# Attention scores of two heads on the two halves of TensorE's rows, with one unpadded copy of the keys

## The diff under test

The keys of both heads are stored once, unpadded, and copied out of PSUM by one instruction on 128 partitions instead of two on 64. A score matmul takes 64 rows: keys and queries of the first head from partitions 0 to 63, those of the second from 64 to 127. Within a key block the two heads follow each other, so the matmuls alternate between the two halves of the rows, each into its head's bank. Both heads' scores now wait together, for the second head's exponential of the step before. The zeroing of the padded halves goes away, and the wait for the ones beside the values moves from the scores to the weighted sums.

```diff
-        C_kt = [at(17728, "C_kt0", [128, 2, SEQ], BF16), at(101696, "C_kt1", [128, 2, SEQ], BF16)]
+        C_kt = [at(17728, "C_kt0", [128, SEQ], BF16), at(101696, "C_kt1", [128, SEQ], BF16)]
...
                 if i:
-                    e.wait_ge(c_zero, 3)
                     for j in range(3):
                         e.wait_ge(FB[0][f"s_x{j}_out"], 16 * NM)
-                e.memset(C_kt[i][0:64, 1, :], 0.0).then_inc(c_zero, 1)
-                e.wait_ge(c_zero, 3 * i + 1)
-                e.memset(C_kt[i][64:128, 0, :], 0.0).then_inc(c_zero, 1)
-                e.wait_ge(c_zero, 3 * i + 2)
-                e.memset(C_vp[i][:, :, 64:128], 1.0).then_inc(c_zero, 1)
+                e.memset(C_vp[i][:, :, 64:128], 1.0).then_inc(c_one, 1)
...
-                    if gi < 2:
-                        e.wait_ge(c_zero, 3 * gi + 3)
...
-                for hh in range(2):
-                    bk = score_bank(gi, kp, hh)
-                    back = 2 if gi == 11 and kp >= 2 else 1
-                    u = 32 * gi + 2 * (kp - back) + hh
-                    if u >= 0 and not (gi == 11 and kp == 1):
-                        e.wait_ge(c_e, u + 1)
-                    o = 0
-                    for kb in (2 * kp, 2 * kp + 1):
-                        lo, hi, c0 = BL[g][kb]
-                        n = hi - lo
-                        mm = e.matmul(bk[:, o:o + n], lhsT=C_kt[s][:, hh, 128 * kb:128 * (kb + 1)], rhs=C_qt[s][:, lo:hi], start=True, stop=True)
-                        o += n
-                    mm.then_inc(c_s, 1)
+                back = 2 if gi == 11 and kp >= 2 else 1
+                u = 32 * gi + 2 * (kp - back) + 1
+                if u >= 1 and not (gi == 11 and kp == 1):
+                    e.wait_ge(c_e, u + 1)
+                o = 0
+                for kb in (2 * kp, 2 * kp + 1):
+                    lo, hi, c0 = BL[g][kb]
+                    n = hi - lo
+                    for hh in range(2):
+                        hs = slice(64 * hh, 64 * hh + 64)
+                        mm = e.matmul(score_bank(gi, kp, hh)[:, o:o + n], lhsT=C_kt[s][hs, 128 * kb:128 * (kb + 1)], rhs=C_qt[s][hs, lo:hi],
+                                      start=True, stop=True)
+                        if kb == 2 * kp + 1:
+                            mm.then_inc(c_s, 1)
+                    o += n
...
             def pv(gi, kp):
                 p, g = head_group(gi)
                 if kp == 0:
                     e.wait_ge(c_v, 8 * gi + 8)
+                    if gi < 2:
+                        e.wait_ge(c_one, gi + 1)
...
-                for hh in range(2):
-                    o = C_kt[gi % 2][hh * 64:(hh + 1) * 64, hh, :].rearrange("p (r l) -> p r l", r=d)
-                    s_ = proj_bank(gi, i)[hh * 64:(hh + 1) * 64, :].rearrange("p (l r) -> p r l", r=d)
-                    op = e.tensor_copy(out=o[:, :, lw * n:lw * (n + 1)], in_=s_)
-                op.then_inc(c_k, 1)
+                o = C_kt[gi % 2][:, :].rearrange("p (r l) -> p r l", r=d)
+                s_ = proj_bank(gi, i)[:, :].rearrange("p (l r) -> p r l", r=d)
+                e.tensor_copy(out=o[:, :, lw * n:lw * (n + 1)], in_=s_).then_inc(c_k, 1)
```

More of the change, by code:

```diff
@@ L185, in build_program @@
         c_w = [sem("C_w0_in"), sem("C_w1_in")]
-        c_bias, c_zero, c_eb, c_m = sem("C_bias_in"), sem("C_zero"), sem("C_eb"), sem("C_m")
+        c_bias, c_one, c_eb, c_m = sem("C_bias_in"), sem("C_one"), sem("C_eb"), sem("C_m")
         c_ebo, c_ebi = sem("C_eb_out"), sem("C_eb_in")
@@ L534, in pool @@
                 if i:
-                    e.wait_ge(c_zero, 3)
                     for j in range(3):
                         e.wait_ge(FB[0][f"s_x{j}_out"], 16 * NM)
-                e.memset(C_kt[i][0:64, 1, :], 0.0).then_inc(c_zero, 1)
-                e.wait_ge(c_zero, 3 * i + 1)
-                e.memset(C_kt[i][64:128, 0, :], 0.0).then_inc(c_zero, 1)
-                e.wait_ge(c_zero, 3 * i + 2)
-                e.memset(C_vp[i][:, :, 64:128], 1.0).then_inc(c_zero, 1)
+                e.memset(C_vp[i][:, :, 64:128], 1.0).then_inc(c_one, 1)
             e.wait_ge(c_ebi, 16)
-            e.wait_ge(c_zero, 6)
+            e.wait_ge(c_one, 2)
             for gi in range(12):
```

## What the kernel has to compute

```python
HEAD_DIM = 64; N_GROUPS = 3; HEADS_PER_GROUP = 8; SEQ = 4096; D_MODEL = 1024
def dilated_attention(xn, w_qkv, w_out, rel_bias):
    qkv = (xn @ w_qkv).reshape(B_, S_, 3, N_GROUPS, HEADS_PER_GROUP, HEAD_DIM)
    q = qkv[:, :, 0] * (HEAD_DIM ** -0.5)
    ...
        for g in range(N_GROUPS):
            ...
            s = jnp.einsum("bqhd,bqkhd->bhqk", qg, kg,
                           preferred_element_type=jnp.float32) + biases[g]
            s = jnp.where(valid[None, None], s, NEG_INF)
            m = jnp.max(s, axis=-1, keepdims=True)
            e = jnp.exp(s - m)
            den = jnp.sum(e, axis=-1)
            o = jnp.einsum("bhqk,bqkhd->bqhd", e, vg.astype(jnp.float32))
            outs.append(o / jnp.transpose(den, (0, 2, 1))[..., None])
            lses.append(m[..., 0] + jnp.log(den))
        alpha = jax.nn.softmax(jnp.stack(lses), axis=0)
        o = jnp.einsum("gbhq,gbqhd->bqhd", alpha, jnp.stack(outs))
    ...
    return o @ w_out
```

## Baseline

| what | value |
|---|---|
| time, median of 3 runs | 3378.37 us (3377.11 to 3538.61) |
| profiled execution, span on the slowest core (its own time) | 3353.6 us |
| spans of the 8 cores in it | 3324.5 to 3353.6 us |
| TensorE, matmuls busy | 3115.6 us, 93% of the span |
| VectorE busy | 1776.1 us, 53% |
| ScalarE busy | 1161.1 us, 35% |
| GpSimd busy | 512.2 us, 15% |
| first to last start of a score matmul | 1549.8 to 2219.6 us |

### Its profile

How to read it: one execution, slowest core, us unless ns; L and a number is a source line. 1 busy time by engine, 2 the same in 40 slices (tenths; PEclk the granted TensorE clock), 3 DMA queues, 4 the chain that set the end, 5 groups by cost and what they waited for, 6 DMA issues and landing times.

```text
span 3353.6 us, 53406 instructions; the slowest of 8 cores (3324.5 to 3353.6 us)
## 1 busy us (share of the span) xinstructions
PE 3115.6 (93%) x18637; PEld 1690.0 (50%) x18736; DVE 1776.1 (53%) x2722; ACT 1161.1 (35%) x1709; POOL 512.2 (15%) x627
## 2 busy tenths in 40 slices
PE   4999999999989999999999999956599999999997
PEld 1444444555444545556767676622255545554553
DVE  2656676661566167525555555546466167518632
ACT  1332323440433054313454545442344044314411
POOL 1000000001000000004666666640000000000000
PEclk9999999999999999999999999967899999999998
DMA  9999651599999235423000000039633223313413
GB/s 200 148 140 123 125 135 60 111 191 145 140 193 189 98 89 140 137 57 93 21 23 21 24 21 23 2 121 309 205 110 118 98 76 120 129 66 93 124 53 85
DMA packets 328946, 365.06 MB, mean 109 GB/s; under 512 B 42480, under 2 KB 306800, under 8 KB 325232
## 3 DMA queue, kind: packets, MB, share of 16 engines
q1 hardware_dynamic: 206688, 289.80, 31.4%
q0 software_dynamic: 112640, 55.05, 15.4%
q10 hardware_dynamic: 9360, 16.78, 2.1%
HBM read 319.85 MB, written 140.34 MB: 137 GB/s over the span
## 4 chain that ended last, share of the span: by engine, by line
PE 83%; DMA 8%; SPq 3%; DVE 3%; issue 2%; ACT 1%; POOL 1%; another core or an unknown queue 0%; DVEq 0%; POOLq 0%; ACTq 0%
PE bank L697 18%; PE bank L677 17%; PE bank L683 17%; PE bank L755 8%; PE bank L613 8%; PE bank L762 5%; DMA A_x<-xT 3%; PE bank L627 2%; PE bank L814 2%; PE bank L790 2%; DMA x_d<-D_x 2%; DMA F_w<-wb_up 2%; DMA A_wci<-conv_in 1%; SPq L447 1%; PE bank L641 1%
## 5 line engine op out<-in xcount | busy, mean ns | idle before, releaser
L677 PE MATMUL bank<-F_xn,F_w 128*128 128x458 bf16 (+2 forms) x3168 | 682.1, 359 | 30.9 <-DMA F_xn<-hn_d 16.0
L683 PE MATMUL bank<-F_xn,F_w 128*128 128x456 bf16 (+2 forms) x3168 | 677.3, 357 | 3.1 <-DVE F_a L1197 3.0
L697 PE MATMUL bank<-F_a,F_wd 128*128 128x456 bf16 (+2 forms) x3168 | 611.0, 355 | 0.0
L677 PEld LDWEIGHTS bank<-F_xn,F_w 128*128 128x128 bf16 x3168 | 310.7, 98 | 337.4 <-issue 40.2
L683 PEld LDWEIGHTS bank<-F_xn,F_w 128*128 128x128 bf16 x3168 | 309.8, 98 | 308.7 <-issue 10.5
L697 PEld LDWEIGHTS bank<-F_a,F_wd 128*128 128x128 bf16 x3168 | 308.7, 97 | 300.4
L962 ACT ACTIVATE F_t<-F_t 128x456 f32<-128x456 f32 (+2 forms) x396 | 230.7, 583 | 650.4 <-DVE F_t L1208 650.2
L1197 DVE TENSOR_TENSOR F_a<-bank,F_t 128x456 bf16<-128x456 f32 (+2 forms) x396 | 250.5, 633 | 276.7 <-ACT F_t L962 275.8
L613 PE MATMUL bank<-A_xn,A_wci 128*128 128x457 bf16 (+1 forms) x1728 | 348.6, 361 | 33.5 <-DMA A_wci<-conv_in 20.0
L1235 DVE TENSOR_TENSOR F_x<-bank,F_x 128x456 f32<-128x456 f32 x144 | 91.0, 632 | 509.2 <-PE bank L697 509.2
L755 PE MATMUL bank<-C_hn,C_w 128*128 128x512 bf16 x1445 | 341.4, 379 | 5.5 <-DVE C_kt L1277 0.8
(11 more groups left out here) (80 smaller groups left out, 2230.2 us busy)
## 6 DMA issues: line engine op xcount, KB each, us to landing
F_w<-wb_up SPq DMA_DIRECT2D x66, 1024.0 KB, 6.0
F_wd<-wb_dn SPq DMA_DIRECT2D x24, 1408.0 KB, 6.5
wb_up<-ffn_up POOLq DMA_DIRECT2D x4, 5632.0 KB, 96.4
F_x<-x_d SPq DMA_DIRECT2D x12, 1824.0 KB, 10.8
D_x<-x_d SPq DMA_DIRECT2D x8, 2048.0 KB, 14.8
x_d<-D_x SPq DMA_DIRECT2D x8, 2048.0 KB, 15.9
A_x<-xT SPq DMA_DIRECT2D x8, 1828.0 KB, 33.7
x_d<-A_x ACTq DMA_DIRECT2D x8, 1820.0 KB, 18.2
```

The lines of the kernel that those rows point to most:

```text
L677: mm = e.matmul(bank[cu % 2][:, 0:n + 2], lhsT=w[:, c, q * 128:(q + 1) * 128], rhs=b["xn"][:, c, m0:m0 + n + 2], start=(c == 0), stop=(c = ...
L683: mm = e.matmul(bank[2 + cu % 2][:, 0:n], lhsT=w[:, c, (2 + q) * 128:(3 + q) * 128], rhs=b["xn"][:, c, 1 + m0:1 + m0 + n], start=(c == 0), ...
L697: mm = e.matmul(bank[DB[u % 3]][:, 0:n], lhsT=b["wd"][wn % 2][:, c, q * 128:(q + 1) * 128], rhs=b["a"][:, c, m0:m0 + n], start=(c == 0), s ...
```

## A guess before measuring

The prediction took TensorE to bound the kernel in the attention stage. From 3378 us it took 16 us for TensorE and 2 us for shorter waits: 3360 us, between 3328 and 3402, with 0.92 on within 2%.

## Timing with the edit

Run time stayed within half a per cent, down by 0.31%.

The changed kernel takes 0.9969 of the time of the kernel before (95% interval 0.9957 to 0.9981). The medians of the undisturbed runs are 3367.0 and 3378.3 us, so about 11 us went (6 to 15 by the interval); runs in which one die ran at a lower clock are left out on both sides. The prediction was 3360 us, between 3328 and 3402.

What follows compares the result with a forecast made beforehand.

Steps and rivals of the forecast that it cites:

- The pairs on the row halves: Attention stage, TensorE: score matmuls on two row halves wholly side by side halve their 0.43 us per step, saving 37 us.
- The change of height: TensorE, twice per step between full-height and half-height weights: estimated 60 ns each, losing 0.12 of the 0.21 us saved.
- The rival of the prediction: TensorE: both height changes uncover the whole 160 ns tail, 0.32 us a step, giving 3397 us; no separate chance stated.
- The key copies: VectorE, attention stage: 96 copies of 689 ns, 66 us, removed off the path; zero to 2 us counted.
- a shorter queue: VectorE: of 24.3 us that weighted sums wait for its additions, 2 us may come back.
- the 18 us that were forecast: Whole kernel: 16 us from TensorE plus 2 us from shorter waits for VectorE, 3378 to 3360 us.
- The 16 us on TensorE's side: Attention stage: what remains of the pairs' saving after the height changes, 176 steps x 0.09 us.

## Looking back

### Why the prediction held in size, and where its sum was wrong

**The main cause.** The row halves, which the change is about, brought nothing: they take 38.3 us out of the scores, and 37.4 us come back, 34.5 where the matmuls change between full and half height twice per step and 2.9 in the last pair of heads, where TensorE waits anyway. With full height put back and all the rest of the change kept (a kernel for timing alone, whose scores add up both heads), the attention stage took 717.4 us instead of 719.6, and the kernel 0.9958 of the time before instead of 0.9969. What the stage did gain came from the new order of the score matmuls (with its one wait for both heads): set alone into the kernel before, it shortened the stage from 723.1 to 717.1 us and the kernel to 0.9977 (0.9961 to 0.9993).

**The pairs on the row halves: right.** The prediction put 37 us on matmuls of different halves running side by side. In the trace the four score matmuls of a step show 0.39 us from first start to last end instead of 0.60, and 38.3 us went over the stage. With both heads put on the same half the scores took 62.0 us between their starts, as much as at full height (60.6): different halves overlap, half height alone saves nothing.

**The change of height: the mis-sized term.** The prediction took 60 ns for each change, 21 us in all, and so kept 16 us on TensorE. Measured are 96 ns into the scores and 92 ns out of them, 18.3 + 16.2 = 34.5 us, and nearly nothing is kept: this term of the sum was too small by 13 us. The rival of the prediction, a whole matmul tail of 160 ns uncovered each time, is too much by about 65 ns. That it is the height and no wait shows in two runs: with full height the two gaps fell from 35.0 and 33.3 us to 17.5 and 17.0, and with one more full-height matmul in the middle of each step the stage grew to 756.1 us, about 0.10 us for each change added. In the profile the next weight load stands behind about 0.2 us of "issue", and the matmul starts with it, where before it had been loaded 0.10 us ahead. The Trainium skill, TensorEngine Tiling (Array Packing), section Tiling Modes, states that changing the tiling mode drains the TensorE; the trace agrees so far as a change has a price here, 92 to 96 ns, while the drain itself is not seen in it.

The gain and the loss don't scale alike. Steps of 256 columns gain 0.20 us by the pairs and lose about 0.19 at the two changes; steps with 192 columns gain only 0.15 and lose the same. In the timelines of core 5 each step of the widest-dilation pairs, which have the 192 columns, became 0.05 us longer, while those of the middle dilation stayed within 0.02 us. The prediction used 0.21 us for all steps.

**The key copies: off the path, as said.** The prediction counted zero to 2 us for 66 us of copies removed, because TensorE still projects the values while they run, and took the 2 us into its sum, as shorter waits of the weighted sums behind a shorter queue. With the copies split in two again the stage stayed at 719.5 us and the time between weighted-sum matmuls at 100.2 us, against 100.6 with one copy: the queue is not what shortened these waits. A single wait of TensorE for a key copy, 0.75 us near the stage's beginning, came back with the split copies.

**What was missing: the phase of VectorE and GpSimd.** The prediction had no term for the moment at which the scores are ready. In the new order the first head's scores are complete about 0.1 us later, ScalarE's exponential and GpSimd's multiplication move with them, and VectorE's division, which had started 80 to 100 ns behind the multiplication and lasted 1.60 to 1.62 us in three places, starts first or alone and lasts 0.69. Two more places fell from 1.01 us. With the new order alone, on one core, the 32 second divisions took 28.5 us instead of 32.0, and the time between weighted-sum matmuls, which wait for the additions behind these divisions, fell from 103.9 to 99.4 us; in the changed kernel it is 100.6. The order also brought 2.0 us at the projections (511.9 against 513.9 us). There the traces show TensorE's clock: behind waits of about 2 us for VectorE's additions the kernel before has eleven short stretches on its eight cores at the lower granted clock, 1.2 instead of 2.4 GHz, with projections starting 427 ns apart instead of 216, and about 1.7 us lost in each. With the order alone no core has one; the changed kernel has four. That the wait is what lowers the clock was not tried by a run of its own.

**What stays open.** The stage became 3.8 us shorter, and the kernel about 11 us faster, with an interval from 6 to 15. At least some 2 us more than the stage accounts for are not found in the traces, whose stretches outside the stage vary between cores by over 10 us. The kernel before beside itself gave 0.9999 (0.9989 to 1.0009), so the comparison explains at most a part. With the order alone the kernel was about 8 us faster (2 to 13), which the stage's 6 us can cover. The remainder may go with the unpadded keys and the missing zeroing (two fills of 3.5 us on GpSimd for each of the two buffers), but this is not shown: the intervals overlap, nothing else was tried, and in the trace of the kernel before nothing waits for these fills but GpSimd's own next fill (0.5 us).

So the range held, and the direction; but the 18 us that were forecast are not the 11 that came. The 16 us on TensorE's side were about 1, and the part of the gain that the runs explain comes from a term that the sum did not have. That the total came out near is luck.

### What to carry to other kernels

Matmuls on the two halves of TensorE's rows run side by side, but each change between half and full height costs about 95 ns here. Group them: with two changes around four matmuls of up to 256 columns the pairs saved 0.15 to 0.20 us and the changes cost 0.19, so the same idea needs more columns between two changes. A busy share of 100% doesn't show such a loss; read the starts of matmuls and weight loads. And before a small gain is put down to the step one had in mind, undo that step alone: here the gain stayed without it.

### What was not expected of the hardware

A VectorE instruction that multiplies two SBUF operands (64x512, float32) lasts 0.69 us, but 1.62 us when it starts 83 ns after a GpSimd multiplication has begun: it ends 0.55 us after that one. Started 10 ns ahead of GpSimd it keeps its 0.69 us, and GpSimd's multiplication lasts 1.70 us instead of 1.15. So 0.1 us of phase, set by the order of matmuls on another engine, took 0.93 us off VectorE and put 0.55 us on GpSimd. The Trainium skill, SBUF — State Buffer, section SBUF: two separate sides, states that VectorE (with two SBUF inputs) and GpSimd share one port pair as an exclusive lock, which whichever starts first holds for its whole instruction; the traces agree, with the two pairs of durations above.

Weight loads for the other height do not run ahead under running matmuls here: on core 5 they start 0.18 to 0.20 us (medians) after the last matmul's start, and the first matmul follows them by 1 to 4 ns, where loads of the same height, in the kernel before, stand 0.08 to 0.11 us ahead.
